# A two-layer decoder trunk on one core: Pool's scaling at another place, the shared weights' gate on VectorE, the last modulation gate on TensorE, another order of rows and splits, and fillers and half products in the opening

**Profiler page.** One profiled execution on the slowest core, in us unless ns is written; L12 is line 12 of the kernel. 1 busy time (PEld: TensorE's weight loads), 2 busy tenths in 40 slices (PEclk: granted clock), 3 DMA queues, 4 the chain that ended last, 5 costly groups with the idle time before them and its releaser, 6 DMA issues.

```text
span 1456.6 us, 18101 instructions
## 1 busy us (share of the span) xinstructions
PE 1410.0 (97%) x6988; PEld 773.5 (53%) x6988; DVE 654.8 (45%) x1234; ACT 394.3 (27%) x630; POOL 49.3 (3%) x39
## 2 busy tenths in 40 slices
PE   8999999999999999998999999799999999999995
PEld 3654444444444444487888887454444444444442
DVE  1686222222222312388878678653333424333325
ACT  1323212112121211253645545422121212111111
POOL 0000200000000000020000000102000000000000
PEclk9999999999999999999999999899999999999998
DMA  9996999999999999978356450659999999999991
GB/s 388 428 416 287 404 428 428 427 428 427 429 428 428 429 427 427 424 274 320 137 186 267 185 203 33 268 222 416 427 426 430 428 428 428 428 427 429 427 428 76
DMA packets 42600, 522.39 MB, mean 359 GB/s; under 512 B 4753, under 2 KB 4881, under 8 KB 7473
## 3 DMA queue, kind: packets, MB, share of 16 engines
q1 hardware_dynamic: 40880, 515.79, 84.9%
q0 software_dynamic: 1664, 5.83, 1.1%
HBM read 520.55 MB, written 1.05 MB: 358 GB/s over the span
## 4 chain that ended last, share of the span: by engine, by line
PE 93%; DVE 4%; ACT 1%; issue 1%; DMA 1%; SPq 0%; DVEq 0%; ACTq 0%
PE psum L1741 30%; PE psum L1791 16%; PE psum L1727 9%; PE psum L1718 8%; PE psum L1884 5%; PE psum L1887 3%; PE psum L1885 3%; PE psum L1655 2%; PE psum L1589 2%; PE psum L1626 2%; PE psum L1888 1%; PE psum L1777 1%; PE psum L1932 1%; PE psum L1955 1%; PE psum L1682 1%; DVE modulation_sums L1014 1%
## 5 line engine op out<-in xcount | busy, mean ns | idle before, releaser
L1741 PE MATMUL psum<-weights,slots_of_tokens 128*64 128x512 f32 x2048 | 450.8, 592 | 0.3
L1741 PEld LDWEIGHTS psum<-weights,slots_of_tokens 128*64 128x64 f32 x2048 | 154.0, 137 | 285.3 <-issue 285.3
L1791 PE MATMUL psum<-weights,hidden_T 128*64 128x512 f32 x1024 | 233.8, 598 | 7.6 <-DVE slots_T L1332 7.6
L1326 DVE TENSOR_TENSOR hidden<-gate,psum 128x256 f32<-128x256 f32 x64 | 27.0, 421 | 327.0 <-ACT gate L874 327.0
L1791 PEld LDWEIGHTS psum<-weights,hidden_T 128*64 128x64 f32 x1024 | 71.2, 136 | 134.9 <-issue 134.9
L1718 PE MATMUL psum<-slot_matrix,h_parts 128*128 128x512 f32 x512 | 141.6, 403 | 0.0
L1727 PE MATMUL psum<-slot_rows,slots_T 128*128 128x512 f32 x512 | 136.9, 410 | 3.8 <-DVE slot_rows L1347 2.2
L1727 PEld LDWEIGHTS psum<-slot_rows,slots_T 128*128 128x128 f32 x512 | 92.2, 190 | 73.0 <-issue 50.3
L1884 PE MATMUL psum<-h_transposed_parts,slice_parts 128*128 128x512 f32 x368 | 131.0, 400 | 0.0
L874 ACT ACTIVATE gate<-psum 128x256 f32<-128x256 f32 x64 | 24.6, 384 | 376.3 <-PE psum L1741 376.3
L1885 PE MATMUL psum<-h_transposed_parts,slice_parts 128*128 128x256 f32 x368 | 102.8, 279 | 0.0
(11 more groups left out here) (214 smaller groups left out, 1455.4 us busy)
## 6 DMA issues: line engine op xcount, KB each, us to landing
weights<-in_exp_w_gu SPq DMA_DIRECT2D x128, 2048.0 KB, 12.5
weights<-in_exp_w_down SPq DMA_DIRECT2D x62, 2048.0 KB, 10.6
weights<-in_attn_w_in SPq DMA_DIRECT2D x27, 1024.0 KB, 7.2
slots_of_tokens<-in_ada_w SPq DMA_DIRECT2D x11, 2048.0 KB, 8.3
weights<-in_ada_w SPq DMA_DIRECT2D x8, 2048.0 KB, 13.9
slice_raw<-in_attn_w_in SPq DMA_DIRECT2D x9, 1024.0 KB, 6.9
weights<-in_ada_w SPq DMA_DIRECT2D x8, 1024.0 KB, 17.5
weights<-in_pool_w_in SPq DMA_DIRECT2D x4, 1024.0 KB, 20.9
```

Of the source, the lines that this page charges most:

```text
L1741: last = mm(PS[j * SLOTS:(j + 1) * SLOTS, BGU, :], XgT[ob][:, k, s0:s0 + SLOTS], gu_w(ws + j, k), start=k == 0, stop=k == KD - 1, tile_pos ...
L1791: last = mm(PS[j * SLOTS:(j + 1) * SLOTS, BD + half, :], HT[:, k, j * SLOTS:(j + 1) * SLOTS], dn_w(ws + j)[:, k, half * HALF:(half + 1) * ...
```

**Starting point.**

| what | value |
|---|---|
| three runs | 1455.13, 1456.96, 1459.32 us; median 1456.96 |
| the profiled execution | 1458.65 us, of which 1456.6 us from its first to its last instruction (the span) |
| PE busy | 1410.0 us (97%), mean granted clock 0.988 |
| DVE, ACT, POOL busy | 654.8, 394.3, 49.3 us |
| chain that ended last | PE 93%, DVE 4%, ACT 1% |
| DMA | 522.39 MB, mean 359 GB/s |

**Computes.**

```python
cs = silu(c)
for i in range(2):
    sh1, sc1, g1, sh2, sc2, g2 = split(cs @ ada_w[i] + ada_b[i], 6)
    hm = x * (1 + sc1) + sh1
    y = (multiscale_pool_mixer, dilated_attention_mixer)[i](hm)
    x = layer_norm(ALPHA * x + (1 + g1) * y, ln1_g[i], ln1_b[i])
    hf = x * (1 + sc2) + sh2
    y = moe_ffn(hf)            # 64 experts, top 8 by sigmoid scores, and one shared expert
    x = layer_norm(ALPHA * x + (1 + g2) * y, ln2_g[i], ln2_b[i])
# pool mixer:  u = hm @ w_in;  z = window means of u - u;  y = (z @ w_grp) * ch_scale @ w_out
# attention:   three dilated groups, 16 heads of 64, ALiBi, groups mixed by log-sum-exp, then @ w_out
# expert:      (silu(x @ wg) * (x @ wu)) @ wd
```

**Modification.** Six pieces; in the diff below unchanged lines are cut.

- Pool's `gain` after the first expert layer waits for `w_lo` to reach `SLICES`, so it runs once the last slice is lowered; the load of the next norm parameters stands behind it on Pool's stream, as before.
- The shared expert's down weights of layer 1 are multiplied by the gate on VectorE, in `moe(1)` ahead of the modulation of tile 1, after a wait for these weights, and no longer on Pool.
- Slice 23 goes from `ON_DVE` to `ON_PE`: no `gemv` in heads 12 and 13; TensorE does the products in two halves, ahead of and behind the transposes of head 15, ScalarE copies, TensorE sums after the last head, VectorE finishes ahead of `norm(2)`. Banks 0 and 1 are used.
- In `moe(1)` ScalarE modulates tile 0 ahead of everything of tile 1, and tile 1 ahead of the second rounding; VectorE modulates tile 1 ahead of both splits.
- The output product of the pool mixer runs all four groups over the first four chunks, then all four over the last four; the first half of its weights is loaded ahead of slice 7's.
- `keep_clock`: 16 to 20, 4 to 7, and new lots of 6, 2 and 5 in the opening; 5 and 7 ahead of the last scatter of the expert layers; 20 to 18 behind the attention.

```diff
@@ -71,10 +71,10 @@
 ADA_SLICES = 2 * MODS * LAYERS
-ON_PE = (10, 11, 12, 13, 14, 15)
+ON_PE = (10, 11, 12, 13, 14, 15, 23)
 QUARTERS = 4
 QCOL = D // QUARTERS
-ON_DVE = (4, 5, 6, 7, 8, 9, 16, 17, 18, 19, 20, 21, 22, 23)
+ON_DVE = (4, 5, 6, 7, 8, 9, 16, 17, 18, 19, 20, 21, 22)
@@ -273,7 +273,11 @@
-            return 3 if n >= 17 else 2 if n == 16 else (6, 7, 4, 5)[n - 12] if n >= 12 else 6 + n % 2
+            return 1 if n == ADA_SLICES - 1 else 3 if n >= 17 else 2 if n == 16 else (6, 7, 4, 5)[n - 12] if n >= 12 else 6 + n % 2
+        def ada_bank(n):
+            return 0 if n == ADA_SLICES - 1 else sum_bank(n)
@@ -444,11 +448,11 @@
-            return (18 + h // 2, h % 2) if h < 10 else (ADA_SLICES - 1, h % 2) if 12 <= h < 14 else None
+            return (18 + h // 2, h % 2) if h < 10 else None
...
-            return 17 + h // 2 if h % 2 == 0 and 2 <= h <= 10 else ADA_SLICES - 1 if h == HEADS - 2 else None
+            return 17 + h // 2 if h % 2 == 0 and 2 <= h <= 10 else None
@@ -541,9 +545,10 @@
             load_ada(6)
-            load_ada(7)
             for i in range(2):
                 sp.dma_start(units(2 * i, 2), a["pool_w_out"][i]).then_inc(wout_in[i], 16)
+                if i == 0:
+                    load_ada(7)
             sp.wait_ge(u_mm, 4)
@@ -724,14 +729,12 @@
             load_router_bias(1)
+            pool.wait_ge(w_lo, SLICES)
             gain(pool, G, step, 1)
...
             first_values(1)
-            pool.wait_ge(shw_in, 64)
-            pool.wait_ge(sum_read, 24)
-            G.tensor_tensor(dn_w(3)[:, :, :], dn_w(3)[:, :, :], gate[:, 1, None, :].broadcast_to([P, KH, D]), ALU.mult).then_inc(shw_gated, 1)
             shared_hidden(1)
@@ -748,7 +751,7 @@
                     act.wait_ge(sum_mm, sums_free(n))
-                copy(sums(n), PS[:, sum_bank(n), :]).then_inc(ada_copied, 1)
+                copy(sums(n), PS[:, ada_bank(n), :]).then_inc(ada_copied, 1)
@@ -854,14 +857,13 @@
                     norm(2, (0,))
-                    deviation_root(2, 1)
                     act.wait_ge(sum_read, 24)
                     modulated(m, 0, 0, 4 * m + 1)
-                    normalised(2, 1)
+                    norm(2, (1,))
                     act.wait_ge(norm_ready, TT * 2 + 2)
                     high(0)
+                    modulated(m, 1, 0, 4 * m + 3)
                     high(1)
-                    modulated(m, 1, 0, 4 * m + 3)
                     shared_parts(0)
@@ -979,6 +981,8 @@
                 if h >= HEADS - HB:
+                    if h == HEADS - 1:
+                        ada_copy(ADA_SLICES - 1)
                     act.wait_ge(o_mm, h + 1)
@@ -1309,8 +1313,13 @@
                     modulated(m, 0, 1, 4 * m + 2)
-                lower_h(0)
+                    lower_h(0)
+                else:
+                    dve.wait_ge(shw_in, 64)
+                    V.tensor_tensor(dn_w(3)[:, :, :], dn_w(3)[:, :, :], gate[:, 1, None, :].broadcast_to([P, KH, D]), ALU.mult).then_inc(shw_gated, 1)
                 modulated(m, 1, 1, 4 * m + 4)
+                if L == 1:
+                    lower_h(0)
                 lower_h(1)
@@ -1460,8 +1469,6 @@
                     slice_low(n + 3)
-                if h >= HEADS - HB and gemv_of_head(h) is not None:
-                    gemv(*gemv_of_head(h))
                 for n in after:
@@ -1484,8 +1491,9 @@
                     slice_low(n + 3)
-                if gemv_of_head(h) is not None and h < HEADS - HB:
+                if gemv_of_head(h) is not None:
                     gemv(*gemv_of_head(h))
+            ada_final(ADA_SLICES - 1)
             norm(2)
@@ -1495,15 +1503,17 @@
-            def ada(n):
-                pe.wait_ge(*loaded(n))
-                if bank_read(n):
-                    pe.wait_ge(sum_read, bank_read(n))
-                for k in range(KD):
+            def ada(n, ks=range(KD)):
+                if ks[0] == 0:
+                    pe.wait_ge(*loaded(n))
+                    if bank_read(n):
+                        pe.wait_ge(sum_read, bank_read(n))
+                for k in ks:
                     cg = 32 * (k % 4)
-                    last = mm(PS[cg:cg + 32, sum_bank(n), :], crep[:, k, :], ada_w(n)[:, k, :], start=k < 4, stop=k >= 4, tile_position=(0, cg))
-                last.then_inc(ada_mm, 1)
+                    last = mm(PS[cg:cg + 32, ada_bank(n), :], crep[:, k, :], ada_w(n)[:, k, :], start=k < 4, stop=k >= 4, tile_position=(0, cg))
+                if k == KD - 1:
+                    last.then_inc(ada_mm, 1)
@@ -1571,15 +1581,18 @@
             pe.wait_ge(ones_ready, 1)
-            keep_clock(16, 7)
+            keep_clock(20, 7)
             pe.wait_ge(const_in, 16)
...
             transpose_quarter(0)
-            keep_clock(4, 7)
+            keep_clock(7, 7)
             pe.wait_ge(ident_ready, 2)
             quarter_ada(0, 0)
+            keep_clock(6, 7)
             quarter_ada(1, 0)
+            keep_clock(2, 4)
             quarter_sum(0)
+            keep_clock(5, 4)
             for q in range(QUARTERS):
@@ -1617,15 +1630,23 @@
             ada_sum(5)
+            def pool_out(t, half, ks):
+                for k in ks:
+                    last = mm(PS[:, mixer_bank(0, t) + half, :], y1T[:, k, t * P:(t + 1) * P], w_out[:, k, half * HALF:(half + 1) * HALF],
+                              start=k == 0, stop=k == KD - 1)
+                return last
+            pe.wait_ge(wout_in[0], 16)
             for t in range(TT):
                 for half in range(2):
-                    for k in range(KD):
-                        if t == 0 and half == 0:
-                            pe.wait_ge(y1_act, max(k + 1, 2))
-                            pe.wait_ge(wout_in[k // 4], 16)
-                        last = mm(PS[:, mixer_bank(0, t) + half, :], y1T[:, k, t * P:(t + 1) * P], w_out[:, k, half * HALF:(half + 1) * HALF],
-                                  start=k == 0, stop=k == KD - 1)
-                    last.then_inc(y_ready, 1)
+                    pe.wait_ge(y1_act, KD // 2 + 2 * t)
+                    pool_out(t, half, range(KD // 2))
+            pe.wait_ge(y1_act, KD)
+            pe.wait_ge(wout_in[1], 16)
+            for t in range(TT):
+                for half in range(2):
+                    pool_out(t, half, range(KD // 2, KD)).then_inc(y_ready, 1)
                     if t == 1 and half == 0:
@@ -1821,6 +1842,8 @@
                             gate_up(it, i + 1, i >= 3)
+                        else:
+                            keep_clock((5, 7)[L], BG)
                         scatter_pair(it, i, lo.accumulated if i == 7 else None)
@@ -1943,6 +1966,9 @@
                     pe.wait_ge(sum_read, 18)
+                if h == HEADS - 1:
+                    pe.wait_ge(p_exp, 2 * HEADS)
+                    ada(ADA_SLICES - 1, range(KD // 2))
                 if h:
@@ -1960,6 +1986,8 @@
                     out_project(c)
+                if h == HEADS - 1:
+                    ada(ADA_SLICES - 1, range(KD // 2, KD))
                 pe.wait_ge(pT_act, h + 1)
@@ -1973,8 +2001,9 @@
                     scores(h + 1)
+            ada_sum(ADA_SLICES - 1)
             out_project(KD - 1)
-            keep_clock(20, 0)
+            keep_clock(18, 0)
             moe(1)
```

**After the run.** Run time went down by 0.96%.

The changed kernel takes 1444.43 us (median of four runs, 1444.36 to 1444.79) against 1456.95 for the kernel before (1455.13 to 1459.32): ratio 0.9904, 95% interval 0.9882 to 0.9927, 12.5 us less. The forecast was 1441, its range 1436 to 1447. The profiled execution took 1444.36 us with a span of 1442.2, so 14.4 us of span are gone, where the sum said 16.1. Two steps are off by 1.7 us each: the sum of the terms, and the way from one execution to the median.

A forecast was written before the change was run, and what follows sets the result against it. TensorE was taken as the bound, gains lying between its dense stretches; 1.2 + 6.1 + 8.1 + 0.7 = 16.1 us off 1458.65 gave 1442.5, less 1.7 to the median: 1441, range 1436 to 1447.

The forecast's parts named there:

- the sum: Whole kernel: the four terms 1.2, 6.1, 8.1 and 0.7 together save 16.1 us.
- the way from one execution to the median: Whole kernel: the runs' median was taken to lie 1.7 us below the profiled execution, turning 1442.5 into 1440.9.
- Opening, 1.2: Opening: fillers hold the clock and halves reorder the output product; the second tile's transposes come 1.2 us earlier.
- Pool's scaling, 6.1: First four heads' projection: without Pool's scaling beside VectorE's multiply-adds, slice 5 ends at 662.9, not 669.04; 6.1 us.
- Last gate and second layer's start, 8.1: Last heads to second expert layer's router: norm starts 3.0 us earlier, logits' copy at 941.8, not 949.89; 8.1 us.
- the third rival: Second expert layer's start: shared weights land 1 to 3 us late and VectorE holds the router; 1442.5 to 1444, chance 0.08.
- The first rival: Last heads: Pool's moved scaling clashes with the softmax reciprocals of heads 14 and 15; 1444 to 1446, chance 0.12.
- the second: Opening: fillers don't hold the clock and halves only delay group 1; 1.2 turns into -1.8, 1444, chance 0.12.
- the fourth: Opening or splits: VectorE isn't the opening's bound, or the splits hide better; 1437 to 1439, chance 0.08.
- the fifth: Last heads: Pool finishes scaling too late and the norm waits for x; slower, 1462 if 5 us past, chance 0.03.
- End, 0.7: Last scatter: fillers keep its eight records at 2.11 us, not 3.68; 0.7 us, between 0 and 1.57.

The follow-up runs named there:

- experiment 4: Kernel before plus one line: Pool waits for the last slice's lowering before it scales x; 1460.90 us, ratio 1.0028 to the kernel before.
- 10: Changed kernel without Pool's wait for the last lowering, with 14 fillers for TensorE in the pause ahead of slice 5; 1448.32 us.
- 1: Kernel before with the whole opening part alone (fillers, output product by halves, order of loads); 1457.24 us, ratio 1.0001 to the kernel before.
- 2: Kernel before with the opening's fillers alone; 1458.41 us, ratio 1.0003 to the kernel before.
- 5: Changed kernel without Pool's wait for the last lowering, so Pool scales x beside the first slices as before; 1448.76 us.
- experiment 11: Changed kernel with a semaphore of its own for the shared down weights; 1444.37 us.
- 3: Kernel before with the output product by halves and the changed order of loads, without fillers; 1458.41 us, ratio 1.0011 to the kernel before.

**Why the prediction was right, and where it was off.**

**Opening, 1.2.** The mechanism was right (clock held, TensorE 2.6 us earlier, group 1 later, VectorE the bound); the size was not. The traces after and before differ by 0.6, and 0.4 of that is there at the first u product already, so the change itself gave 0.2, up to 0.7 against experiment 4's trace, whose opening is the old one. Group 1's gating came at 88.89, not 88.4, since the output product began at 68.09, not 67.7.

**Pool's scaling, 6.1.** Measured 6.1 between these two traces, as worked out; but the reading behind it, that VectorE is slow there and not TensorE, tells only half. Of the 6.14 us that go between the copies of slices 4 and 5, 3.34 are TensorE's pause, which VectorE causes. Most of the other 2.80 is slice 5 at the lower clock: from the end of the pause to its copy 8.49 us, against 5.95 in 10, where the clock held. The prediction has no word of this clock. And the term took for the price an execution with the deepest fall of the clock among the five traces with Pool's scaling at its old place and no fillers in the pause. That the size came out is therefore partly luck: the term was read from the same execution of the kernel before that it is measured against. Over the five it is 3.2 to 5.8 us of column B; taking the wait out of the changed kernel costs 4.3 of the median.

**Heads.** No term stood for the 0.7 us that TensorE lost between slice 5 and slice 39. About 0.33 of it lies between slices 5 and 8: their copies follow each other at 5.54 to 5.55 us in the kernel before (669.04 to 685.67) and in 1, 2 and 5, where the clock had fallen, and at 5.64 to 5.66 in all others (662.29 to 679.25 after), though the granted clock reads 1.00 again in both; why isn't shown. About 0.35 is after slice 8, and there the kernel before is the odd one: 193.97 us to the last slice's copy, and 194.1 to 194.4 in all others.

**Last gate and second layer's start, 8.1.** Measured 7.7, in the parts foreseen: 2.55 for the norm's start (3.0 foreseen), 5.2 behind it (5.1). Shared weights landed 11.0 us after their issue and held TensorE 1.05 us; experiment 11 shows that this cost nothing, and VectorE's gating at 927.22 has no idle time ahead of it, which refutes the third rival. The 7.7 are again a price of one trace: from slice 39's lowering to the logits' copy the old code takes 48.2 to 48.4 us in the traces of before, 1 and 3 and 51 in that of 2, the new 40.5. Gating 2.29, splits 2.0 and the clock at 1.00 were as forecast. The first rival fell with the reciprocal's 0.17 us, the second with the clock of 1.00 in the opening, the fourth with the time, the fifth with Pool's end at 908. The measured 1444.4 is nearer to what the first three rivals gave (1442.5 to 1446) than to 1441, so the time alone couldn't have told them from the forecast; these rows do.

**End, 0.7.** Measured 0.5: the scatter takes 2.11 us for eight as forecast, with 0.57 us of idle time ahead.

**From one execution to the median: the step that failed.** The sum subtracted the 1.7 us by which the profiled execution of the kernel before lay above its median, as if the changed kernel's would do the same. It lies 0.07 below its own. The 1.7 us were no constant around the span: the old stretches scatter (B, C and E), and the change takes them out; its four runs spread over 0.4 us. So the terms came to 14.4 where the sum said 16.1, and the offset was 0 where 1.7 was taken; 3.4 us together. The forecast had its sign and range right, since the four terms stayed within their bounds and the two misses together were smaller than the range's 6 us on that side.

**What to carry to other kernels.**

A wait of TensorE can have two prices, the wait and the lower clock behind it, and here the second one differed between traces of the same code (6.53 or 3.70 us for one product): price it as a range, and take several profiles before a term rests on it. Moving an instruction out of a clash pays only if nothing with the same needs stands at its new place; look up every instruction that runs there and what it reads. A wait that a trace names is worth its length only if no other chain reaches the same place at the same time.

**What was not expected of the hardware.**

Waits of TensorE of the same 3.6 us, in the same code, were followed by a product of 6.5 to 6.7 us at the lower clock in three traces and by one of 3.70 in two. Pauses of 3.34 us, behind VectorE rows alike within 0.1 us, were followed by a mean clock of 0.68 over 10 us in one trace and of 0.83 in three others, and the slices next to be projected came 2% faster than where the clock hadn't fallen. The changed kernel, whose longest pause of TensorE is 1.71 us, repeats within 0.5 us; the kernel before spread over 9.5 us in the 31 runs beside experiments 1 to 4 and over 11.3 in all 65 (1452.4 to 1463.7).
